# Residual sent to memory during the expert layer; 96 slots for block products in place of 70, and 24 u and 32 v blocks in the two gate stretches

## The diff under test

`w_blk` grows to 96 slots and takes over the memory of `x_res`, `big`, `wbuf` and `scr`. The residual lies in slots 80 to 95; it is stored to `out` at the start of an expert layer and loaded again once 80 v blocks are done. 24 u blocks stand in gate stretch 0 (three in each four sub-steps) and 32 v blocks in gate stretch 1 (one in each sub-step); between them are 32 pairs and 8 single u blocks. The last 64 v blocks stay. In the gate stretches VectorE does 36 and 40 steps in place of 21 and 21, the `feed` before stretch 1 goes from 41 to 30, the one after it from 75 to 60, which leaves 14 steps in place of 22 behind the v blocks. The scores of tiles 0 and 1 move to slots 64 to 79.

```diff
--- before.py
+++ after.py
@@ -55,20 +55,25 @@
 LAG, WAIT = 32, 4
 GROUPS_16 = STEPS // TOPK
 HALF = NKEY // 2
-SLOTS = 70
+SLOTS = 96
 SPARE = SLOTS - HALF
+X_SLOT = SLOTS - 16
+SC_SLOT = HALF
+U_GATES = 24
 PAIRS = NKEY // 2
 BATCH = 8
 SUBS = DTOK // BATCH
 CHUNK_ORDER = [(0, 0), (0, 1), (2, 1), (2, 0), (3, 1), (3, 0), (1, 0), (1, 1)]
 LATER_ROWS = list(range(8, 16)) + list(range(8))
-FIRST_V = list(range(16, HALF)) + list(range(SPARE, 16)) + list(range(SPARE))
-U_SLOTS = list(range(16, HALF)) + list(range(16)) + list(range(HALF, SLOTS)) + FIRST_V[:NKEY - SLOTS]
+FIRST_V = list(range(SPARE, HALF)) + list(range(16, SPARE)) + list(range(16))
+U_SLOTS = (list(range(16, HALF)) + list(range(16)) + list(range(X_SLOT, SLOTS)) + list(range(SC_SLOT, SC_SLOT + 8)) +
+           list(range(SPARE, HALF)) + list(range(SC_SLOT + 8, X_SLOT)))
 U_BLOCKS = U_SLOTS[:HALF] + [s + HALF - SPARE for s in U_SLOTS[HALF:]]
-V_SLOTS = FIRST_V + list(range(32, SLOTS)) + list(range(SPARE, 32))
+V_SLOTS = FIRST_V + list(range(X_SLOT, SLOTS)) + list(range(SPARE, X_SLOT))
 V_BLOCKS = V_SLOTS[:HALF] + [s + HALF - SPARE for s in V_SLOTS[HALF:]]
 SCORE_PAIRS = (24, 28)
-EARLY_GELUS, LATE_GELUS = {5: 0, 13: 1, 21: 2, 31: 3}, {38: 5, 44: 6, 50: 7, 56: 8, 62: 9}
+EARLY_GELUS, LATE_GELUS = {5: 0, 13: 1, 21: 2, 31: 3}, {47: 6, 52: 7, 56: 8, 59: 9}
+GATE_GELUS = ({14: 4, 29: 5}, {3: 10, 15: 11, 28: 12})
 PGROUPS = 4
 EPS = 1e-6
 LOWEST = -3.0e38
@@ -158,7 +163,7 @@
         psum = ctx.enter_context(nc.psum_tensor("psum", [P, 8, 512], F32))
 
 
-        x_res = sb("x_res", [P, LAT, D])
+        w_blk = sb("w_blk", [P, SLOTS, DTOK])
         mod_row = sb("mod_row", [P, 6 * D])
         ident = sb("ident", [P, P])
         ones = sb("ones", [P, P])
@@ -168,6 +173,15 @@
         ssq = sb("ssq", [P, 8])
         rms = sb("rms", [P, 8])
         rinv = sb("rinv", [P, 8])
+
+
+        def flat(ap):
+            return ap.rearrange("p a b -> p (a b)")
+
+        big = flat(w_blk[:, 0:32, :])
+        wbuf = flat(w_blk[:, 32:64, :]).rearrange("p (b n) -> p b n", b=2)
+        scr = flat(w_blk[:, SC_SLOT:SC_SLOT + 16, :])
+        x_res = flat(w_blk[:, X_SLOT:SLOTS, :]).rearrange("p (t d) -> p t d", t=LAT)
 
 
         w_full = [sem(f"w_full{i}") for i in range(2)]
@@ -207,17 +221,14 @@
         v_full = [sem(f"v_full{i}") for i in range(RING)]
         ub_full = [sem(f"ub_full{i}") for i in range(DRING)]
         vb_full = [sem(f"vb_full{i}") for i in range(DRING)]
-        stored = sem("stored")
+        stored, x_out, x_in = map(sem, ("stored", "x_out", "x_in"))
 
 
         with ExitStack() as scope:
             def tmp(name, shape, dt=F32):
                 return scope.enter_context(nc.sbuf_tensor(name, shape, dt))
 
-            big = tmp("big", [P, 8192])
-            wbuf = tmp("wbuf", [P, 2, 4096])
             h_t = tmp("h_t", [P, KD, TT * P])
-            scr = tmp("scr", [P, 4096])
             mask_le = tmp("mask_le", [P, P])
             mask_ge = tmp("mask_ge", [P, P])
             mask_lt = tmp("mask_lt", [P, P])
@@ -271,8 +282,7 @@
             def tmp2(name, shape, dt=F32):
                 return scope.enter_context(nc.sbuf_tensor(name, shape, dt))
 
-            w_blk = tmp2("w_blk", [P, SLOTS, DTOK])
-            v_ring = tmp2("v_ring", [P, RING + 2, D])
+            v_ring = tmp2("v_ring", [P, RING, D])
             u_blk = tmp2("u_blk", [P, DRING, D])
             v_blk = tmp2("v_blk", [P, DRING, D])
             h_row = tmp2("h_row", [P, GT, D])
@@ -284,12 +294,9 @@
             tab = tmp2("tab", [P, DT, 3, SEL])
             tab_t = tmp2("tab_t", [P, 3, DTOK])
             top_i = tmp2("top_i", [P, CROWS, TOPK], U32)
-            best = tmp2("best", [P, CHEADS, TOPK])
             pos = tmp2("pos", [P, CHEADS, TOPK], U32)
             part = tmp2("part", [P, 2, CSEL], U32)
             ids = tmp2("ids", [P, STEPS], U32)
-            soft = tmp2("soft", [P, CHEADS, TOPK])
-            soft_e = tmp2("soft_e", [P, CHEADS, TOPK])
             soft_s = tmp2("soft_s", [P, 2, CHEADS])
             gate = tmp2("gate", [P, GT, SEL])
             dots = tmp2("dots", [P, 2, TOPK])
@@ -300,18 +307,16 @@
         top_v, top_f = (o1_odd[:, 2 * b:2 * b + 2, :].rearrange("p a b -> p (a b)").rearrange(
             "p (c k) -> p c k", c=CROWS) for b in range(2))
         part_f, ids_f = (o1_odd[:, 4 + 2 * b:6 + 2 * b, :] for b in range(2))
+        best, soft, soft_e = (o1_even[:, b, :].rearrange("p (h k) -> p h k", h=CHEADS) for b in range(3))
         u_buf = [mod_row[:, j * D:(j + 1) * D] for j in range(RING)]
         v_buf = [v_ring[:, j, :] for j in range(RING)]
-        dump = v_ring[:, RING, :]
-
-        def flat(ap):
-            return ap.rearrange("p a b -> p (a b)")
+        dump = flat(o2[:, 1, :, :])
 
         h_tok23 = flat(w_blk[:, 0:8, :]).rearrange("p (t d) -> p t d", t=DT)
         h_q = w_blk[:, 8:16, :]
         keys = flat(w_blk[:, 16:24, :])
         q_t = w_blk[:, 24:26, :]
-        scores01 = flat(v_ring[:, RING - 2:RING + 2, :]).rearrange("p (t s) -> p t s", t=GT)
+        scores01 = flat(w_blk[:, SC_SLOT:SC_SLOT + 16, :]).rearrange("p (t s) -> p t s", t=GT)
         scores23 = flat(w_blk[:, 0:16, :]).rearrange("p (t s) -> p t s", t=DT)
         h_mid = flat(w_blk[:, 0:16, :]).rearrange("p (t d) -> p t d", t=LAT)
         pl_t = flat(w_blk[:, 16:32, :]).rearrange("p (k t) -> p k t", k=KD)
@@ -426,20 +431,27 @@
                 sp.dma_start(keys, a["keys"][layer]).then_inc(in_keys, 16)
                 for i in range(DRING):
                     u_load(layer, i)
+                sp.wait_ge(h_ready, TT + LAT + 2 * LAT * layer)
+                sp.dma_start(out.rearrange("(t p) d -> p t d", p=P), x_res[:, :, :]).then_inc(x_out, 16)
                 for m in (2, 3, 0, 1):
                     weights(m % 2, a["q_w"][layer, m], 4096)
                 for i in range(DRING, HALF):
                     u_load(layer, i)
                 for i in range(DRING):
                     v_load(layer, i)
-                for i in range(HALF, SLOTS):
+                for i in range(HALF, HALF + U_GATES + DRING):
                     u_load(layer, i)
-                for i in range(SLOTS, NKEY):
+                for j in range(SPARE):
+                    v_load(layer, j + DRING)
+                    u_load(layer, HALF + U_GATES + DRING + j)
+                for i in range(HALF + U_GATES + DRING + SPARE, NKEY):
                     u_load(layer, i)
-                    if i - SLOTS + 1 >= DRING:
-                        v_load(layer, i - SLOTS + 1)
-                for i in range(NKEY - SLOTS + 1, NKEY):
+                for i in range(SPARE + DRING, NKEY):
                     v_load(layer, i)
+                    if i == HALF + 16 + DRING:
+                        sp.wait_ge(vb_done, layer * NKEY + HALF + 16)
+                        sp.wait_ge(x_out, (layer + 1) * 16)
+                        sp.dma_start(x_res[:, :, :], out.rearrange("(t p) d -> p t d", p=P)).then_inc(x_in, 16)
                     if i == HALF + DRING:
                         sp.wait_ge(ub_done, (layer + 1) * NKEY)
                         if layer == 0:
@@ -449,9 +461,9 @@
                             sp.dma_start(pool_row, rows(a["pool_scale"])).then_inc(in_row, 16)
                         else:
                             sp.dma_start(nw_two[:, 0:D], rows(a["final_norm_w"])).then_inc(in_fin, 16)
-                    if layer == 0 and i in (HALF + 16 + DRING, HALF + 32 + DRING):
-                        m = (i - HALF) // 32
-                        sp.wait_ge(vb_done, HALF + 16 * (m + 1))
+                    if layer == 0 and i in (HALF + 32 + DRING, HALF + 48 + DRING):
+                        m = (i - HALF) // 16 - 2
+                        sp.wait_ge(vb_done, HALF + 16 * (m + 2))
                         weights(m, a["pool_m"][m], 4096)
                 sp.wait_ge(u_done, (layer + 1) * STEPS)
                 if layer == 0:
@@ -466,6 +478,7 @@
                 bias_rows(1, 5, 6, in_nextb)
                 peer_loads(1)
             store(1)
+            sp.wait_ge(x_out, 16 * layers)
             sp.wait_ge(stored, n.own(stored))
 
 
@@ -535,8 +548,6 @@
                     if i >= LAG:
                         s = i - LAG
                         k = layer * STEPS + s
-                        if s == 3:
-                            pool.wait_ge(idx_ready, 4 * layer + 2)
                         if s >= RING:
                             pool.wait_ge(v_done, k - RING + 1)
                         pool.sem_inc(v_go, 1)
@@ -777,6 +788,11 @@
                         act.wait_ge(tab_ready, 2 * layer + 1)
                     if p == SCORE_PAIRS[1]:
                         act.wait_ge(tab_ready, 2 * layer + 2)
+                    if p == HALF // 2:
+                        act.wait_ge(x_out, (layer + 1) * 16)
+                        act.wait_ge(idx_ready, 4 * layer + 2)
+                    if p == PAIRS - 4:
+                        act.wait_ge(idx_ready, 4 * layer + 4)
```

(55 more changed lines are left out.)

## What the kernel has to compute

```python
q = (xb @ q_w).reshape(-1, 8, 2, 128)
s = einsum('thkc,hknc->thkn', q, keys)             # 128 scores for each head and half
s1, i1 = top_k(s[:, :, 0], 16); s2, i2 = top_k(s[:, :, 1], 16)
cand = s1[..., :, None] + s2[..., None, :]         # 16 x 16 pairs for each head
top, pos = top_k(cand, 16); idx = take(i1 * 128 + i2, pos)
g = softmax(top)
a = gelu(einsum('td,thkd->thk', xb, u[idx]))
x = x + m5 * einsum('thk,thkd->td', g * a, v[idx])
```

## Baseline

| | |
|---|---|
| time, median of 3 | 3768.73 us (3768.09 to 3771.15) |
| profiled execution | 3769.41 us, span 3767.6 us |
| busy: PE, DVE, POOL, ACT | 89%, 72%, 39%, 25% of the span |
| mean granted clock of TensorE | 0.905 |
| moved by DMA | 942.96 MB, mean 250 GB/s; the two gather queues' share (q0) 536.94 MB, plain loads (q1) 381.65 MB |
| largest DVE waits, whole span | for mod_row<-in_u,ids 147.9 us, for v_ring<-in_v,ids 172.5 us, for gate products (PE L1169) 215.6 us |
| largest PE waits named | for v_blk<-in_v 31.7 us, for u_blk<-in_ut 20.2 us |

### One profiled run, no edit

The page is one execution under the profiler, slowest core; times in us unless marked ns, Lnnn a source line. Parts: engine busy times, 40 slices in busy tenths (PEclk is TensorE's granted clock), DMA queues, the critical chain, the costliest instruction groups (busy, mean ns, idle before and its releaser), DMA issues. The chain is left out here.

```text
span 3767.6 us, 36935 instructions
## 1 busy us (share of the span) xinstructions
PE 3360.5 (89%) x12618; PEld 2289.0 (61%) x12618; DVE 2729.0 (72%) x5033; ACT 944.5 (25%) x2060; POOL 1454.0 (39%) x1341
## 2 busy tenths in 40 slices
PE   7999999889999889999988884999978999988991
PEld 4555555545888776666673331788877666666440
DVE  5788787732899879956386666599978966468667
ACT  2233343311211382000480002221156010075000
POOL 0233233200134434456136662023443447425775
PEclk7999999989999868999868996999976999976995
DMA  5222333223479958999559994269975999856997
GB/s 206 90 95 95 103 112 111 95 89 117 145 260 351 355 177 301 375 376 409 197 182 375 409 405 144 95 207 334 331 295 187 385 355 405 347 160 236 409 409 279
DMA packets 245036, 942.96 MB, mean 250 GB/s; under 512 B 28017, under 2 KB 28145, under 8 KB 239601
## 3 DMA queue, kind: packets, MB, share of 16 engines
q0 software_dynamic: 147456, 536.94, 38.9%
q1 hardware_dynamic: 95376, 381.65, 27.0%
q10 hardware_dynamic: 2016, 22.02, 1.6%
HBM read 938.40 MB, written 2.10 MB: 250 GB/s over the span
## 5 line engine op out<-in xcount | busy, mean ns | idle before, releaser
L533 POOL DMA_INDIRECT mod_row<-in_u,ids x512 | 641.1, 1252 | 1466.5 <-DVE dots L1656 1012.9
L1152 PE MATMUL psum<-v_blk,w_blk 128*128 128x512 f32 x2048 | 947.7, 614 | 35.7 <-DMA v_blk<-in_v 31.7
L875 PE MATMUL psum<-h_d,u_blk 128*128 128x256 f32 x4096 | 939.0, 387 | 29.2 <-DMA u_blk<-in_ut 20.2
L875 PEld LDWEIGHTS psum<-h_d,u_blk 128*128 128x128 f32 x4096 | 793.4, 195 | 201.1 <-issue 64.1
L1253 DVE SCALAR_TENSOR_TENSOR y_acc<-v_ring,wts,y_acc 128x1024 f32<-128x1024 f32 x508 | 654.1, 1288 | 179.5 <-DMA v_ring<-in_v,ids 172.5
L1656 DVE CUSTOM_DVE_ANT_0 mod_row<-mod_row,h_row 128x1024 f32<-128x1024 f32 x512 | 626.0, 1225 | 153.1 <-DMA mod_row<-in_u,ids 147.9
L1152 PEld LDWEIGHTS psum<-v_blk,w_blk 128*128 128x128 f32 x2048 | 395.1, 197 | 510.0 <-issue 406.5
L543 POOL DMA_INDIRECT v_ring<-in_v,ids x512 | 604.4, 1180 | 258.5 <-issue 149.5
L875 PE MATMUL psum<-h_t,wbuf 128*128 128x512 f32 (+1 forms) x1152 | 424.9, 526 | 0.0
L781 ACT ACTIVATE w_blk<-psum 128x512 f32<-128x512 f32 x128 | 76.2, 597 | 1156.6 <-PE psum L875 1131.0
L796 ACT ACTIVATE o<-iota,tab_t 128x128 f32<-128x128 f32 x1024 | 312.4, 387 | 104.7 <-PE psum L1169 104.2
(11 more groups left out here) (244 smaller groups left out, 3195.7 us busy)
## 6 DMA issues: line engine op xcount, KB each, us to landing
u_blk<-in_ut SPq DMA_DIRECT2D x256, 512.0 KB, 6.7
v_blk<-in_v SPq DMA_DIRECT2D x256, 512.0 KB, 6.8
wbuf<-in_mod_wt SPq DMA_DIRECT2D x80, 512.0 KB, 3.3
wbuf<-in_q_w SPq DMA_DIRECT2D x12, 2048.0 KB, 8.4
wbuf<-in_xbc_w ACTq DMA_DIRECT2D x7, 2048.0 KB, 7.9
wbuf<-in_mod_w SPq DMA_DIRECT2D x4, 2048.0 KB, 11.1
wbuf<-in_out_w SPq DMA_DIRECT2D x4, 2048.0 KB, 7.8
mod_row<-in_u,ids POOLq DMA_INDIRECT x512, 8.3
```

Source lines behind the costliest of these rows:

```text
L533: pool.indirect_dma_start(u_buf[k % RING], None, a["u"], bass.IndirectOffsetOnAxis(ids[:, i:i + 1], 0)).then_inc(u_full[k % RING], 16)
L875: ins = mm(dst, lhs(j), rhs(j), start=(j == 0), stop=(j == k - 1))
L1152: ins = mm(psum[:, 4 + 2 * t + h, :], w_blk[:, V_SLOTS[i], t * P:(t + 1) * P], v_blk[:, k % DRING, h * 512:(h + 1) * 512], start=(i == 0), ...
```

## On the chip

Run time went down by 6.3%.

The changed kernel takes 3534.30 us (median of 4, 3529.16 to 3535.55), the kernel before 3768.61 us on the same chip: a ratio of 0.9374, 95% interval [0.9358, 0.9391], 234 us less. The forecast was 3668 us, so the direction was right and the gain more than twice the forecast one.

The account below looks back on a forecast made before the run. Between the gate stretches VectorE, with gathers limited at first by DMA, was to bound the kernel, in them TensorE; 30 - 110 + 68 - 38 made 50 us less a layer, 100 in all: 3668 us, range 3610 to 3735.

Parts of the forecast that it names:

- Between the stretches: Between the gate stretches: 58 pairs (390 us) become 240 us of TensorE; VectorE is longer, 280 us taken, 110 less.
- the term that was mis-sized: Gate stretches: 16 weight loads at 0.186 us, 3.0 us a sub-step; about 180 us for 150 and 220 for 152.
- The clock: Gate stretches: woven blocks hold the clock near 1.0; one u block in four sub-steps lifts it to 0.67, none leaves 0.50.
- The rival in which the clock stays at 0.67: Gate stretches: 171 and 214 us of TensorE work take about 255 and 320; time near 4020 us; chance of slower 0.10.
- Last v blocks and tail: Last stretch: 64 v blocks, 240 us for 250; then 14 steps for 22 at about 2.5 us; together 38 less.
- The residual's trips: The residual's store and load, 4 MB a layer: they hide.
- The sum: Each expert layer: 30 - 110 + 68 - 38, 50 us less, 100 in all.

## Review

### Why the forecast had the direction and missed the size

**The main cause.** The gate stretches of the kernel before ran TensorE at a mean granted clock of 0.65, and so had far more room than their rows show: TensorE was busy 119 of 140 us, which looks like 21 us free. Adding 18 products of a u block's size to each stretch, which nobody reads (18 x 3.50, about 63 us of TensorE work a stretch, 72 products in the kernel) cost nothing: 3767.23 us against 3768.56, ratio 0.9994 [0.9982, 1.0007], with the clock at 1.00 and the stretch at 137 us against 139. The change fills the same room with useful blocks, 18 u and 26 v a layer, which takes them out of the part between the stretches (408 to 283 us in the first layer) for 11 and 29 us more in the two stretches.

**Between the stretches.** Forecast: 280 us, set by VectorE and DMA and no longer by TensorE, 110 less than 390. Measured: 283 us, from 408. That was right in mechanism and in length. The starting value of 390 us was low: the forecast took 6.7 us for a pair of a v and a u block, from counting instructions in a window, but these are the starts in the kernel before:

```profile
1829.73 3.62 PE L875 MATMUL psum<-h_d,u_blk 128*128 128x256 f32 x16
1833.18 3.60 PE L1152 MATMUL psum<-v_blk,w_blk 128*128 128x512 f32 x8
1836.62 3.62 PE L875 MATMUL psum<-h_d,u_blk 128*128 128x256 f32 x16
```

A pair takes 6.9 us, 10 us more over 58 pairs; the other 8 us lie at the edges, the first v block of stretch 1 among them. At the end of this part the changed kernel has TensorE only 28.08 of 50 us busy with VectorE at 44.37 (1700 to 1750 us; 20.7 us of TensorE's idle time are one piece just ahead of stretch 1, at 1729). With the gather steps put back where they were, 11 more of them in this part, it took 312 us and the kernel 3638.27 us.

**Gate stretches: the term that was mis-sized.** Forecast: 3.0 us of gate products in each sub-step, from 16 weight loads of 0.186 us, so 180 and 220 us in all. This took the duration of one record as the distance from one product to the next. The distance can be read from the starts where TensorE is never idle. In stretch 1 of the changed kernel, with start and busy time in us:

```profile
1812.97 3.65 PE L1168 MATMUL psum<-v_blk,w_blk 128*128 128x512 f32 x8
1816.46 1.89 PE L1185 MATMUL psum<-o_even,o 128*128 128x64 f32 x16
1818.19 3.65 PE L1168 MATMUL psum<-v_blk,w_blk 128*128 128x512 f32 x8
1821.68 1.89 PE L1185 MATMUL psum<-o_odd,o 128*128 128x64 f32 x16
```

The 16 gate products of a sub-step take 1.73 us, 0.11 us each, though one matmul is recorded with 273 to 278 ns and its weight load with 192 ns. A v block takes 3.49 us (forecast 3.65). A u block takes 3.50 us in the kernel with the added products: the forecast's 3.1 us, 16 recorded loads of 0.19 us, has the same fault the other way, as the distance is 0.22 us. At half the clock the gate products take twice as long, as in these rows of the kernel before, at a clock of 0.50:

```profile
1404.99 3.64 PE L1169 MATMUL psum<-o_even,o 128*128 128x64 f32 x16 [0.98 <-ACT o L799]
1408.42 3.62 PE L1169 MATMUL psum<-o_odd,o 128*128 128x64 f32 x16
```

That is 3.43 us for 16, so the forecast's 3.0 us is near the price at half the clock, though it assumed the full one. Stretch 1 of the changed kernel is 32 x (3.49 + 1.73) = 167 us, as measured, and 53 us under the forecast: 42 of them are the gate products (55 us in place of 97), 5 the v blocks (112 in place of 117), the rest hand-overs between engines that never came. Stretch 0 took 150 us, 30 under the forecast: 42 less for the gate products, 10 more for the u blocks (24 x 3.50 = 84 us in place of 74), and 11 us of waiting where 9 were allowed. (One block of each stretch lies ahead of its first gate product, so these shares hold to some 3 us.) The forecast also started from 150 and 152 us where 139 and 138 were measured, so as differences the two stretches missed by 19 and 39 us. The Trainium skill's page "TensorE: Matmul & The Clock Gate", section "Back-to-back issue gap", says that the spacing of matmuls in a stream is set by weight load and matmul together, pipelined; by that rule the recorded durations can't be added up, and the trace agrees, 0.11 us apart with records of 0.19 and 0.27 us.

**The clock.** Forecast: the woven blocks hold it near 1.0, read from one u block in four sub-steps giving 0.67 and none giving 0.50. Measured: 0.97 and 0.98 over the two stretches of the changed kernel. Moving only the gather steps into the stretches left it at a mean of 0.64 and 0.63, so it is TensorE's own work that holds the clock. The Trainium skill's page "TensorE: Matmul & The Clock Gate", section "What's actually happening", puts it as "activity releases the throttle"; the trace agrees, 0.65 to 1.00 by added products alone. The rival in which the clock stays at 0.67 didn't come about.

**What sets the stretches now.** In stretch 0 it is mostly VectorE: 36 gather steps beside the one-hots, 142.81 of 150 us busy (the forecast had 160 for it); it waited 1.3 us for DMA there. In stretch 1 it is TensorE, 166.68 of 167 us, and VectorE's steps are hidden. These are the two windows of the changed kernel:

```profile
1297.00:1447.00 150.00, 142.85 (x878) 130.45 (x877) 142.81 (x203) 112.98 (x284) 80.14 (x71) 0.97 0.94 346
...
1729.00:1896.00 167.00, 166.68 (x756) 106.29 (x757) 154.03 (x216) 108.23 (x273) 90.61 (x81) 0.98 0.95 353
```

With the same blocks but 21 steps in place of 36 stretch 0 took 137 us, and with 21 in place of 40 stretch 1 took 168, no less than 167.

**Blocks and steps together.** The blocks (with the slots and the residual's trips that they need) alone bring 130 us (3638.27 us), the steps alone 20 (3748.14 us), both 234: 84 us belong to neither. Moved steps without moved blocks only make VectorE wait behind 58 pairs, a whole window of 50 us with VectorE at 0.00; moved blocks without moved steps make TensorE wait for VectorE, a window with TensorE at 2.58 us. The forecast priced only both together and said nothing of either alone.

**Last v blocks and tail.** Forecast: 38 us less, 10 of them in the last 64 v blocks and so 28 in the tail. Its own terms give only 20 for the tail, 8 steps fewer at 2.5 us. Measured in the first layer: 3 and 28. That the tail's 28 came true is luck: 14 steps took 27 us, 1.9 us each, where 22 took 55, 2.5 each. In the trace the first six of the 14 rows are added back to back in 8.2 us, without a wait for a gather, after VectorE had waited for the last v block. In the second layer the last v blocks took 8 us more (236, then 244) and the tail 38 less. In the first layer the last v blocks stay at 260 us: DMA is at 409 GB/s, its ceiling, for most of that stretch, and TensorE waits for v blocks. These are windows of the changed kernel in that stretch, then the issue of the residual's load by source line (the first of the two is at 1972.2 us):

```profile
1955.00:1975.00 20.00, 20.00 (x47) 8.34 (x45) 12.35 (x16) 0.00 (x0) 12.03 (x11) 1.00 1.03 409
1975.00:1995.00 20.00, 11.24 (x22) 4.47 (x22) 10.02 (x14) 0.00 (x0) 8.53 (x9) 0.77 1.03 409
...
2115.00:2135.00 20.00, 19.41 (x45) 8.66 (x46) 0.00 (x0) 0.00 (x0) 0.00 (x0) 1.00 0.45 148
```

```profile
L454 SPq DMA_DIRECT2D w_blk<-out x2: 379/379/379, 1972.2 to 3311.7; - x2
DMA to landing us min/median/max: 16.6/16.6/16.6
```

The load is issued at 1972.2 us and takes 16.6 us to land; in the window right behind TensorE drops from 20.00 to 11.24 us and its clock to 0.77. The last of the windows shows what is left: VectorE has done its 60 steps and waits for TensorE (56.5 us in all), with DMA at 148 GB/s.

**The residual's trips.** Forecast: they hide. Not quite: without both transfers the kernel took 3522.78 us, 11.5 less, by intervals that just overlap. The load is 2.1 MB, 5 us at 409 GB/s, in the stretch where DMA is the limit, as the rows above show. Without it the dip behind 1975 us is gone; these are windows of the kernel without the transfers, at the same place in its first and second layer:

```profile
1981.00:2001.00 20.00, 19.81 (x46) 8.10 (x44) 12.34 (x16) 0.22 (x1) 15.93 (x11) 1.00 1.03 410
...
3329.00:3349.00 20.00, 19.47 (x46) 8.23 (x45) 11.54 (x16) 0.21 (x1) 14.36 (x10) 1.00 1.03 409
```

In the second layer the changed kernel has TensorE at 14.05 of 20 us from 3325 to 3345, behind its load. The last v blocks took 4 us less without the transfers in the first layer and 12 less in the second; why so unequal stays open, and the store was not tried apart from the load.

**The sum.** Forecast a layer: 30 - 110 + 68 - 38 = -50. Measured in the first: 11 - 125 + 29 - 31 = -116. Of the 66 us between, 58 are the two gate stretches (19 and 39), 15 the part between them, and the end of the layer takes 7 back. What wasn't tried is how few products keep the clock at 1.00, and whether VectorE could be given fewer steps in stretch 0 and more in the last stretch with gain.

### What to carry to other kernels

A stretch in which TensorE is nearly always busy but at a granted clock of 0.5 to 0.7 can have room for more TensorE work, up to what it would hold at the full clock, here about 63 us in 140; adding products that nobody reads shows at once how much, before any data is moved. Price a run of small matmuls by the distance between starts in a stretch without idle time, at the clock they will have (0.11 us here), never by the duration of one record (0.19 or 0.27 us). When work is moved from one limit to another, move the other engine's work with it: here 130 and 20 us alone were 234 together.

### What the runs showed of the hardware

- With 289 more matmuls in a stretch of 140 us (881 for 592) the stretch did not get longer, and its clock went from 0.65 to 1.00. Small products with 64 columns alone left TensorE at 0.50, 1.2 GHz, though it was 17.32 of 20 us busy (kernel before, 1400 to 1420 us).
- From start to start at the full clock an f32 matmul instruction with its own weight load takes 0.11 us with 64 columns, 0.22 us with 256 and 0.43 us with 512, where their records last 0.27, 0.38 and 0.59 us.
- DMA held about 409 GB/s for some 200 us on end with gathers and plain loads together (before, 2005 to 2245 us; after, 1915 to 2115 us). The Trainium skill's page "DMA: Bandwidth & Descriptors", section "Where 436 GB/s comes from", takes about 358 GB/s, half of what two cores share, as what binds between the chip's memory and SBUF. The trace differs: with this one core at work it was 409, and the measurement decides.
- VectorE's and GpSimd's work beside TensorE was not slowed by the fuller stretches: in gate stretch 0 a weighted v row took 1283 ns in the changed kernel and 1281 before, and GpSimd's instruction for a gather of u rows 1231 and 1218 ns.
